# Two-layer decoder trunk with product-key experts on 8 cores: one 8 KB gather for an expert's U and V rows, and dots, gelu and V sums in batches of two slots

### What is the reference?

```python
def peer(h, w_q, sub_keys, u_tab, v_tab):
    B, S, D = h.shape
    T = B * S
    xt = h.reshape(T, D)
    q = (xt @ w_q).reshape(T, PEER_HEADS, 2, PEER_HALF)
    sc = jnp.einsum('thpd,hpnd->thpn', q, sub_keys).astype(jnp.float32)
    s_half, i_half = lax.top_k(sc, PEER_TOPK)
    cand = s_half[:, :, 0, :, None] + s_half[:, :, 1, None, :]
    cand_id = i_half[:, :, 0, :, None] * PEER_N_KEYS + i_half[:, :, 1, None, :]
...
    top_s, top_pos = lax.top_k(cand, PEER_TOPK)
    ids = jnp.take_along_axis(cand_id, top_pos, axis=-1)
    gates = jax.nn.softmax(top_s, axis=-1).astype(h.dtype)
...
    def expert_block(args):
        xc, idc, gc = args
        act = jax.nn.gelu(jnp.einsum('td,tkd->tk', xc, u_tab[idc])) * gc
        return jnp.einsum('tk,tkd->td', act, v_tab[idc])
...
def reference(x, c, positions, ...):
...
    for i in range(DEPTH):                       # DEPTH = 2, N_A = 1
        m = cond[:, 6 * i:6 * i + 6]
        h = modulate(rmsnorm(x, norm_mix[i]), m[:, 0], m[:, 1])
        if i < N_A:
            y = s5_mixer(h, ...)
        else:
            y = window_attention(h, k_sh, v_sh, ...)
        x = x + m[:, 2][:, None, :] * y
        h = modulate(rmsnorm(x, norm_ffn[i]), m[:, 3], m[:, 4])
        x = x + m[:, 5][:, None, :] * peer(h, peer_w_q[i], peer_sub_keys[i], peer_u[i], peer_v[i])
        if i == N_A - 1:
            k_sh, v_sh = shared_kv(x, ...)
    return modulate(rmsnorm(x, final_norm), ...)
```

### What does the change do?

The host lays U and V of one expert side by side, so that one gather fetches 8 KB a row into a ring of 6 places of 1 MB, and there are 192 gathers. The dots, the gelu, the weighing and the V sums go through the 32 slots of a group in batches of two: after two dots VectorE waits for the gelu of these two and weighs them, and TensorE sums them. Routing of the next group is cut into 16 steps, one after every second dot, and the columns of condition weights and the small steps of norms, rotation and keys are put at fixed slots among the dots. TensorE does the query and K/V projections between its sums, in other PSUM banks (`QUERY_BANKS`, `KEY_SCORE_BANKS`). A place of the ring comes free when both halves have been used; the weights that are loaded late into the ring wait for the U half or the V half of its last use.

```diff
-GATHERS = 13
-
-
-ORDER = [(_k, _g, _s) for _g in range(SEEN + 1) for _k in "uv" for _s in range(EXPERT_SLOTS)]
+GATHERS = 6
+
+
+ORDER = [(_g, _s) for _g in range(SEEN + 1) for _s in range(EXPERT_SLOTS)]
 GATHER_AT = {which: n for n, which in enumerate(ORDER)}
 
 
-USED = {}
-_count = {"dot": 0, "sum": 0}
-for _k in "uv":
-    for _g in range(SEEN + 1):
-        for _s in range(EXPERT_SLOTS):
-            _by = "dot" if _k == "u" else "sum"
-            _count[_by] += 1
-            USED[_k, _g, _s] = (_by, _count[_by])
+BATCH = 2
+BATCHES = EXPERT_SLOTS // BATCH
...
-LAST_OF_0 = 2 * SEEN * EXPERT_SLOTS - GATHERS
+LAST_OF_0 = SEEN * EXPERT_SLOTS - GATHERS
 LATE_ROWS = [("w_o", _m) for _m in range(4, KC)] + [("peer_q1", _m) for _m in range(KC)]
-LATE_PLACE = {_which: (LAST_OF_0 + _i) % GATHERS for _i, _which in enumerate(LATE_ROWS)}
+assert len(LATE_ROWS) == 2 * GATHERS
+LATE_PLACE = {_which: ((LAST_OF_0 + _i) % GATHERS, _i // GATHERS) for _i, _which in enumerate(LATE_ROWS)}
...
-        gathered = area(2560, GATHERS, D)
+        gathered = area(2560, GATHERS, 2 * D)
...
-                by, count = USED[ORDER[LAST_OF_0 + i]]
-                sp.wait_ge({"dot": s_dot, "sum": s_vsum}[by], count)
-                sp.dma_start(gathered[:, LATE_PLACE[name, m]], SOURCE[name][m]).then_inc(s_late, 16)
+                sp.wait_ge(s_vsum if i >= GATHERS else s_dot, LAST_OF_0 + i % GATHERS + 1)
+                sp.dma_start(late_rows_at(name, m), SOURCE[name][m]).then_inc(s_late, 16)
...
-            used = {"dot": s_dot, "sum": s_vsum}
-            for n, (table, g, s) in enumerate(ORDER):
-                if table == "u" and s % TOPK == 0:
+            for n, (g, s) in enumerate(ORDER):
+                if s % TOPK == 0:
                     pool.wait_ge(s_ids, 2 * g + s // TOPK + 1)
 
                 if n >= GATHERS:
-                    by, count = USED[ORDER[n - GATHERS]]
-                    pool.wait_ge(used[by], count)
+                    pool.wait_ge(s_vsum, n - GATHERS + 1)
                 nc.gpsimd.indirect_dma_start(
-                    gathered[:, n % GATHERS], None, (U_TAB if table == "u" else V_TAB)[g // SEEN],
+                    gathered[:, n % GATHERS], None, UV_TAB[g // SEEN],
                     bass.IndirectOffsetOnAxis(ids[:, g % 3, s:s + 1], 0),
                     bounds_check=N_EXPERTS - 1, oob_is_err=False).then_inc(s_got[n % GATHERS], 16)
...
-            def gelu_experts(g):
-
-                act.wait_ge(s_dot, EXPERT_SLOTS * (g + 1))
-                nc.scalar.activation(act_gelu[:, g % 2], act_sum[:, g % 2], ACT.Gelu_apprx_tanh).then_inc(s_egelu, 1)
...
             for g in range(SEEN):
+                if g:
+                    tokens_out(g - 1, SUM_BANKS, *summed(g - 1))
+                for b in range(BATCHES):
+                    gelu_experts(g, b)
+                    if b == 4 and g + 2 < SEEN:
+                        scores_out(g + 2)
+                    if b == 9 and g + 1 < SEEN:
+                        repeat_tokens(g + 1)
+                    if b == 14 and g + 1 < SEEN:
+                        exp_gates(g + 1)
+                    if b == 6 and g == 1:
+                        angles_out()
+                    if b == 5 and g == 2:
+                        part_norm(0, OWN)
+                    if b == 12 and g == 2:
+                        query_parts_out()
+                    if b == 6 and g == 3:
+                        queries_out()
+                    if g == 4:
+                        if b == 3:
+                            last_squares()
+                        if b == 5:
+                            part_norm(1, P)
+                        if b == 7:
+                            last_modulate()
+                        if b == 11:
+                            values_out(0, P, (s_kv, 1), KV_BANK)
+                        if b == 13:
+                            keys_out(0, P)
...
+            HALF_STEPS = 7
+            ROUTE_STEPS = 2 * HALF_STEPS + 2
+
+            def route_half(g, h, step):
...
+            def route(g, step):
+
+                if step < 2 * HALF_STEPS:
+                    route_half(g, step // HALF_STEPS, step % HALF_STEPS)
+                if step == 2 * HALF_STEPS:
+                    v.tensor_tensor(gate[:, g % 2], t_top, t_top[:, :, 0:1].broadcast_to([P, 2, TOPK]), ALU.subtract)\
+                        .then_inc(s_gsub, 1)
+                if step == 2 * HALF_STEPS + 1:
+                    dve.wait_ge(s_gexp, g + 1)
+                    do(v.tensor_reduce(gsum[:, g % 2], gate[:, g % 2], axis=AX.X, op=ALU.add))
+                    do(v.reciprocal(gsum[:, g % 2], gsum[:, g % 2]))
+                    do(v.tensor_tensor(gate[:, g % 2], gate[:, g % 2],
+                                       gsum[:, g % 2].unsqueeze(2).broadcast_to([P, 2, TOPK]), ALU.mult))
...
-            def dots(g, meanwhile=None):
+
+            def route(g, step):
+
+                if step < 2 * HALF_STEPS:
+                    route_half(g, step // HALF_STEPS, step % HALF_STEPS)
+                if step == 2 * HALF_STEPS:
+                    v.tensor_tensor(gate[:, g % 2], t_top, t_top[:, :, 0:1].broadcast_to([P, 2, TOPK]), ALU.subtract)\
+                        .then_inc(s_gsub, 1)
+                if step == 2 * HALF_STEPS + 1:
+                    dve.wait_ge(s_gexp, g + 1)
+                    do(v.tensor_reduce(gsum[:, g % 2], gate[:, g % 2], axis=AX.X, op=ALU.add))
+                    do(v.reciprocal(gsum[:, g % 2], gsum[:, g % 2]))
+                    do(v.tensor_tensor(gate[:, g % 2], gate[:, g % 2],
+                                       gsum[:, g % 2].unsqueeze(2).broadcast_to([P, 2, TOPK]), ALU.mult))
+
+            def dots(g, meanwhile):
 
                 dve.wait_ge(s_ht, g + 1)
                 for s in range(EXPERT_SLOTS):
-                    n = GATHER_AT["u", g, s]
+                    n = GATHER_AT[g, s]
                     k = n % GATHERS
                     dve.wait_ge(s_got[k], 16 * (early_got[k] + n // GATHERS + 1))
-                    count = USED["u", g, s][1]
-                    if count > 2:
-                        dve.wait_ge(s_dot, count - 2)
-                    v.scalar_tensor_tensor(dump[count % 2], gathered[:, k], 1.0, h_tok, ALU.mult, ALU.mult,
+                    if n >= 2:
+                        dve.wait_ge(s_dot, n - 1)
+                    v.scalar_tensor_tensor(dump[n % 2], gathered[:, k, 0:D], 1.0, h_tok, ALU.mult, ALU.mult,
                                            accum_out=act_sum[:, g % 2, s:s + 1]).then_inc(s_dot, 1)
-                    if meanwhile is not None:
-                        meanwhile(s)
-
-            def weigh(g):
-
-                dve.wait_ge(s_egelu, g + 1)
-                do(v.tensor_tensor(act_gelu[:, g % 2], act_gelu[:, g % 2],
-                                   gate[:, g % 2].rearrange("p a b -> p (a b)"), ALU.mult))
-                v.tensor_tensor(spread[:, g % 2], select.unsqueeze(1).broadcast_to([P, EXPERT_SLOTS, OWN]),
-                                act_gelu[:, g % 2].unsqueeze(2).broadcast_to([P, EXPERT_SLOTS, OWN]), ALU.mult)\
+                    meanwhile(s)
+                    if s % BATCH == BATCH - 1:
+                        weigh(g, s // BATCH)
+
+            def weigh(g, b):
+
+                slots = slice(BATCH * b, BATCH * b + BATCH)
+                dve.wait_ge(s_egelu, BATCHES * g + b + 1)
+                do(v.tensor_tensor(act_gelu[:, g % 2, slots], act_gelu[:, g % 2, slots],
+                                   gate[:, g % 2].rearrange("p a b -> p (a b)")[:, slots], ALU.mult))
+                v.tensor_tensor(spread[:, g % 2, slots], select.unsqueeze(1).broadcast_to([P, BATCH, OWN]),
+                                act_gelu[:, g % 2, slots].unsqueeze(2).broadcast_to([P, BATCH, OWN]), ALU.mult)\
                     .then_inc(s_spread, 1)
...
+            COLUMN_AT = ((), (11, 15, 19), (15, 19, 23, 27), (9, 11, 15, 19), (1, 3, 7, 9, 11, 15, 17, 19, 25),
+                         (3, 5, 7, 9, 11, 13, 15, 17, 19, 21, 23, 25, 27))
+
             def beside(g):
 
                 def meanwhile(s):
-                    if s == 10 and g:
+                    if s % 2 == 0 and g + 1 < SEEN:
+                        route(g + 1, s // 2)
+                    if s == 5 and 0 < g < SEEN:
                         x_update(g - 1, window(g - 1), 5)
-                    if s == 18 and g == 4:
-                        dve.wait_ge(s_pstd, 2)
-                        do(v.reciprocal(rstd_part[:, 0:P], std_part[:, 0:P]))
-                        v.tensor_tensor(sq_part, xT[:, :, LAST], rstd_part[:].unsqueeze(1).broadcast_to([P, KC, P]),
-                                        ALU.mult).then_inc(s_lastn, 1)
-                    if s == 12 and g == 1:
+                    if s == 7 and g == 0:
+                        early_biases()
+                    if s == 9 and g == 1:
                         angles()
+                    if s == 7 and g == 2:
```

(200 more changed lines are left out.)

112 lines of the change are left out of this document (31 added, 81 removed).

### What did one profiled run look like?

The page is one execution under the profiler, slowest core; times in us unless marked ns, Lnnn a source line. Parts: engine busy times, 40 slices in busy tenths (PEclk is TensorE's granted clock), DMA queues, the critical chain, the costliest instruction groups (busy, mean ns, idle before and its releaser), DMA issues.

```text
span 984.0 us, 9013 instructions; the slowest of 8 cores (899.0 to 984.0 us)
## 1 busy us (share of the span) xinstructions
PE 537.5 (55%) x2976; PEld 256.8 (26%) x2976; DVE 604.5 (61%) x1351; ACT 141.0 (14%) x285; POOL 443.3 (45%) x451
## 2 busy tenths in 40 slices
PE   4699878792008930578009850087355856700197
PEld 1388567681002210212003110021121112300022
DVE  7897755666668067832867353692588019797723
ACT  6765111111001000100000010010021002200000
POOL 3025021106465665556655653466756400057661
PEclk9899989986557975799559995589768995655598
DMA  8976989989999999999999999999989997899994
GB/s 271 290 239 182 325 264 332 315 283 291 333 316 340 318 320 329 322 317 322 325 323 316 333 325 332 333 307 353 396 304 356 364 331 237 293 303 323 326 380 166
DMA packets 87822, 305.86 MB, mean 311 GB/s; under 512 B 13152, under 2 KB 13792, under 8 KB 87392
## 3 DMA queue, kind: packets, MB, share of 16 engines
q0 software_dynamic: 60128, 216.56, 66.2%
q1 hardware_dynamic: 26928, 88.02, 27.3%
q10 hardware_dynamic: 720, 0.71, 0.2%
HBM read 305.12 MB, written 0.13 MB: 310 GB/s over the span
## 4 chain that ended last, share of the span: by engine, by line
DMA 44%; PE 29%; issue 12%; DVE 9%; POOL 4%; another core or an unknown queue 1%; ACT 1%; POOLq 0%; DVEq 0%; ACTq 0%; SPq 0%
DMA big<-u_tab,big 24%; PE upper L1830 13%; DMA big<-v_tab,big 12%; POOL big L718 4%; PE lower L1599 3%; PE lower L1690 3%; DMA ring<-peer_wq 2%; DMA scan_cols<-w_cond 1%; DMA big<-w_cond 1%; DMA ring<-w_glu 1%; DVE pT_before L1352 1%; DMA ring<-w_out 1%; PE lower L1874 1%; DVE big L1185 1%
## 5 line engine op out<-in xcount | busy, mean ns | idle before, releaser
L1830 PE MATMUL upper<-big 128*32 128x512 f32 x768 | 272.9, 652 | 342.2 <-DVE big L1362 299.1
L718 POOL DMA_INDIRECT big<-u_tab,big x192 | 190.4, 992 | 250.4 <-DVE big L1332 122.2
L718 POOL DMA_INDIRECT big<-v_tab,big x192 | 207.5, 1081 | 123.2 <-PE upper L1830 50.9
L1352 DVE SCALAR_TENSOR_TENSOR big<-big,inner 128x1024 bf16<-128x1024 f32 x96 | 117.1, 1220 | 154.5 <-DMA big<-u_tab,big 145.8
L1830 PEld LDWEIGHTS upper<-big 128*32 128x32 f32 x768 | 64.6, 115 | 536.8 <-DVE big L1362 301.0
L1352 DVE SCALAR_TENSOR_TENSOR pT_before<-big,inner 128x1024 bf16<-128x1024 f32 x96 | 117.1, 1220 | 42.1 <-DMA big<-u_tab,big 30.5
L1599 PE MATMUL lower<-big,ring 128*128 128x160 f32 x384 | 62.8, 324 | 12.1 <-DMA ring<-peer_wq 5.4
L1599 PEld LDWEIGHTS lower<-big,ring 128*128 128x128 f32 x384 | 58.8, 208 | 16.8 <-DMA ring<-peer_wq 5.7
L531 POOL DMA_DIRECT2D big<-w_cond x28 | 15.1, 540 | 85.3 <-DVE big L1036 47.4
L922 ACT ACTIVATE act_gelu<-big 128x32 f32<-128x32 f32 x6 | 1.4, 229 | 266.7 <-DVE pT_before L1352 215.2
L930 ACT COPY big<-upper 128x512 f32<-128x512 f32 x10 | 5.5, 588 | 206.0 <-PE upper L1830 147.5
(11 more groups left out here) (319 smaller groups left out, 744.2 us busy)
## 6 DMA issues: line engine op xcount, KB each, us to landing
cring<-w_cond SPq DMA_DIRECT2D x31, 512.0 KB
big<-w_cond POOLq DMA_DIRECT2D x28, 512.0 KB, 11.9
cond_late<-w_cond SPq DMA_DIRECT2D x28, 512.0 KB
big<-w_cond SPq DMA_DIRECT2D x22, 512.0 KB, 9.2
scan_cols<-w_cond SPq DMA_DIRECT2D x9, 512.0 KB, 12.4
ring<-w_glu SPq DMA_DIRECT2D x8, 512.0 KB, 9.3
ring<-w_out SPq DMA_DIRECT2D x8, 512.0 KB, 9.0
ring<-peer_wq SPq DMA_DIRECT2D x8, 512.0 KB, 10.1
```

The costliest lines, as they stand in the source:

```text
L718: nc.gpsimd.indirect_dma_start(gathered[:, n % GATHERS], None, (U_TAB if table == "u" else V_TAB)[g // SEEN], bass.IndirectOffsetOnAxis(id ...
L1352: v.scalar_tensor_tensor(dump[count % 2], gathered[:, k], 1.0, h_tok, ALU.mult, ALU.mult, accum_out=act_sum[:, g % 2, s:s + 1]).then_inc(s ...
L1830: done = mm(bank[SUM_BANKS[half]][part, :], spread[:, g % 2, s], gathered[:, k, half * 512:half * 512 + 512], start=s < QUAD, stop=s >= EX ...
```

### What were the times without the change?

| | before |
|---|---|
| time, median of 3 | 978.77 us (977.92 to 984.76) |
| profiled execution, core 3 (the slowest) | span 984.0 us |
| spans of the cores | 899.0 to 984.0 us |
| busy: PE, DVE, ACT, POOL | 537.5, 604.5, 141.0, 443.3 us |
| moved by DMA | 305.86 MB, mean 311 GB/s |
| GpSimd's DMA queue (gathers and some columns) | 216.56 MB, 66.2% of the engines' span |
| chain that ended last: DMA, PE, issue, DVE | 44%, 29%, 12%, 9% |
| gathers | 192 of U, 192 of V |

### What did the forecast say?

The prediction took DMA, at a rate shared by two cores, to bound the expert stages. It summed 979 + 8 (ends of the gathers) - 6 (less idle DMA, steadier demand) = 981 us, 8 in 10 between 955 and 1000.

### What happened to the run time?

New time over old: 0.9755, so faster.

| | before | after |
|---|---|---|
| time, median of 4 runs each, same chip | 979.63 us | 959.03 us (954.08 to 961.42) |
| ratio of the times, 95% interval | | 0.9755 (0.9712 to 0.9797) |
| profiled execution, core 3 (slowest in both) | 984.0 us | 952.3 us |
| busy: PE, DVE, ACT, POOL | 537.5, 604.5, 141.0, 443.3 us | 572.4, 626.6, 162.0, 246.8 us |
| moved by DMA | 305.86 MB, mean 311 GB/s | 305.85 MB, mean 321 GB/s |

The change made the kernel 2.1% faster by the medians and 2.5% by the ratio; the ratios of this document leave out runs in which the cores of one die ran slower than the others, so they can differ a little from the quotient of the medians.

What follows compares the result with a forecast made beforehand.

Steps and rivals of the forecast that it cites:

- Bound by DMA: Expert stages, slowest core: DMA busy 0.99 to 1.00 at 321 to 332 GB/s, so V sums beside dots only remove hidden idle time.
- At that shared limit I expect little from longer rows: Gathers: about 322 GB/s looks shared by two cores; 8 KB rows got no term in the sum.
- The rival that was written down: Gathers: 8 KB rows raise the rate some 4% over 680 us, ending near 952 us; faster by over 1% had 0.33.
- The late ends of the gathers: Before attention and at the end: last rows still need dot, gelu, weighing and sums, about 4 us more each, +8.
- The credit of -6 us for less idle DMA: Around attention's projections: less idle DMA and steadier demand, taken as -6 us.
- The sum of the schedule's parts: Whole kernel: +8 us for the gathers' ends and -6 us for less idle DMA, from 979 to 981 us.
- The six places of 1 MB kept the queues full: Gather ring: six 1 MB slots hold nearly what 13 of 0.5 MB did, so queues should stay full.
- stall to 1000 us: Expert batches: engines waiting on each other may empty the six slots, reaching 1000 us; slower by over 1% had 0.34.

### Why was the prediction wrong?

The prediction was 981 us, no change to speak of, by this reasoning: the expert stages are bound by DMA, the change moves the same bytes, so only the ends of the gathers move. The kernel took 959.03 us for 979.63 us, which lies inside the predicted range of 955 to 1000 us. The main cause is the longer rows: one gather of 8 KB a row in place of two of 4 KB. With the old schedule and only the rows doubled, the kernel took 945.57 us for 976.58 us (ratio 0.9693, 0.9625 to 0.9762).

- **Bound by DMA: right.** The DMA engines are busy 0.99 of the stretch from 230 to 650 us before and after. That TensorE's V sums now run beside the dots gained nothing to speak of: with the new schedule and rows of 4 KB the kernel took 977.76 us for 976.58 us (ratio 1.0035, 0.999 to 1.008).
- **"At that shared limit I expect little from longer rows": this step failed, and it is the main one.** Rows of 8 KB raised the rate from 324 to 338 GB/s at the same busy share, and with the new schedule and only the rows halved the gain in time was gone. The prediction saw that core 1 drew 406 GB/s when its neighbour was light, took 322 GB/s for the ceiling of a core with a busy neighbour, and gave the longer rows no term in its sum. That the neighbour matters holds: with 4 KB rows core 1 had 360 GB/s where core 3 had 324. That 322 GB/s was the ceiling does not: core 3, its neighbour as busy, went to 338. The Trainium skill's HBM Reference, in its section "Specifications (TRN2)", says that two cores share one memory domain and each gets about half of 716 GB/s when both stream, about 358 GB/s. By that statement there was room above 322 GB/s, and the traces agree. A shared limit does not say that the rate under it is independent of how the bytes are cut.
- **The rival that was written down was the real course, for the first five groups.** It asked for some 4% more rate over 680 us of gathers and gave 952 us. The rate rose by 4.3% in the stretch from 230 to 650 us, and groups 0 to 4 became 29.3 us shorter in the profiled executions. Group 5, which it counted too, did not become shorter.
- **The late ends of the gathers: right in kind, too large for the first.** About 4 us more for each end, +8 us in all, was forecast. The turn of group 4's sum starts 4.8 us after the last rows landed, where before it was 2.7 us: 2.1 us more. At the very end it is 6.6 us after them; in the old schedule with 8 KB rows it is 2.8 us, so 3.8 us more:

```profile
926.49 12.06 DMA big<-uv_tab,big
938.59 1.98 PE upper L1834 x8
941.39 1.99 PE inner L1851 x16
```

- **The credit of -6 us for less idle DMA** did not show. Attention and the query projection, up to the first gather of group 5, took 63.1 us before and 60.1 after, but 60.9 in the old schedule with 8 KB rows and 60.9 in the new one with 4 KB rows. The sum of the schedule's parts, +2 us by the prediction, is the run with the new schedule and 4 KB rows: +0.35%, with zero inside its interval.
- **The six places of 1 MB kept the queues full: right.** The busy share did not fall over the stretch from 230 to 650 us, and no stall to 1000 us came.

What the gain of longer rows consists of is settled in part. With the long rows left, and a second, tiny gather behind each so that there were 384 gather instructions again, the kernel took 963.96 us for 975.46 us (ratio 0.9897, 0.9826 to 0.9967): still faster than with 4 KB rows (1.0035), and slower than the changed kernel (0.9755). So the rows have a part of their own, and the number of instructions, with their small packets, has another, at most about half. Rows of 16 KB in the old schedule brought 338 and 343 GB/s on the two cores of the pair and 943.57 us for 975.46 us (0.9663), no clear step beyond 8 KB. The Trainium skill, in "DMA: Bandwidth & Descriptors", section "Why small descriptors are slow (HBM only)", names a fixed overhead of about 3 cycles per packet and 32 bytes of metadata per operation; an estimate from that page, with 128 beats of 32 bytes for 4 KB, is about 3% at 4 KB and half of it at 8 KB, a gain of 1.5%. Measured on core 3 were 4.3% for the whole change, and 3.0% (338 for 328 GB/s) between the new schedule with 8 KB rows and with 4 KB rows, part of which goes with the instructions. So the direction agrees; the estimate is the smaller number, and what else an 8 KB row saves, in the DMA engine or in the memory, stays open.

That the changed kernel is at 0.9755 and the old schedule with long rows at 0.9693 suggests that the new schedule costs half a per cent, but the intervals overlap. In the profiled executions of these two, core 3 needed 551.8 and 555.0 us for groups 0 to 4, and 108.7 and 99.9 us for group 5. So if the schedule costs something, it is in the last group; but there the neighbour ended 17 us ahead of core 3 in the first and 32 us in the second, and a core whose neighbour is light gets a higher rate here (360 for 324 GB/s). It is argued, not shown.

### What carries over to other kernels?

When DMA is busy 0.99 and the bytes are fixed, ask how they are cut: a change of the row from 4 KB to 8 KB, with half as many gathers, was worth 3% of this kernel. Busy share says that an engine is never idle, not that it moves what it could; compare GB/s at equal share between row sizes before calling a rate a ceiling. Where rows of two tables are always fetched by the same index, joining them is such a change, and it can be timed without the new schedule by fetching other rows of the right length.

### What did the runs show of the hardware?

Gathers of 8 KB rows in place of 4 KB raised the rate from 324 to 338 GB/s on a core whose neighbour gathers too, at a DMA busy share of 0.99 in both, and from 360 to 370 GB/s on core 1, whose neighbour is light.

Each gather instruction brought 16 small packets besides its rows (3072 fewer with 192 instructions fewer), and a gather of only two rows of 64 bytes brought 32 (6144 more with 192 of them).

TensorE's granted clock was lower during the V sums when they were spread evenly. The groups of instructions, after (busy, mean ns of one | idle before, releaser), show 896 ns a matmul of these sums where the page of before had 652:

```profile
L1890 PE MATMUL upper<-big 128*32 128x512 f32 x768 | 316.8, 896 | 295.3 <-DVE big L1417 295.3
```

In the stretch of group 5 below TensorE works 13.64 of 25 us in short bursts with waits between, and the granted clock is 0.57 of full speed, near the lower of its two levels (0.50, 1.2 GHz). In the dense block of sums before, 24.24 of 25 us, it was 1.00 (2.4 GHz). First after, then before:

```profile
875.00:900.00 25.00, 13.64 (x34) 2.54 (x32) 15.71 (x33) 0.81 (x4) 10.03 (x8) 0.57 0.99 330
```

```profile
950.00:975.00 25.00, 24.24 (x77) 6.63 (x74) 7.39 (x15) 0.70 (x2) 9.89 (x9) 1.00 0.79 311
```

The DMA share stayed at 0.99 in that stretch of group 5. At the very end the lower clock shows in the profiled execution: the last turn of the sum took 3.64 us for 1.99 us before, and from the start of the turn to the end of the kernel went 10.6 us for 8.9 us. That differs from run to run: the same schedule with 4 KB rows, and with the tiny gathers, had 1.99 us and 8.9 us there. The last turns of the kernel before and of the one with the tiny gathers:

```profile
975.08 1.99 PE inner L1847 x16
```

```profile
947.28 1.99 PE inner L1913 x16
```
